# Sample token sets at other head steps, and VectorE's count a head earlier, in a two-layer decoder step

## The diff under test

The token sets 0 to 7 start in the steps 0, 1, 2, 3, 5, 6, 8, 9 instead of 0 to 7. All four pieces of a set and their readers move with it: each condition on `s` becomes a look-up in `PAST_STEP`. Step 4 has no `turn_past`, step 7 neither; steps 8 and 9 have one. The window scores (`qbc`) of a sample stay in step `b`. The partial logits (`md`, `part_logits`) move from step 10 to step 11, behind the last set's sums, and the last matmuls wait for ScalarE's copy of set 7's `ol`. On VectorE the count of head `s - 1` moves from behind the maxima of head `s` to ahead of them.

```
+PAST_STEP = (0, 1, 2, 3, 5, 6, 8, 9)
 WINDOW_STEP = (8, 9, 10)
+PART_STEP = 11
...
 (TensorE; the plan of banks, ScalarE and VectorE alike)
-                    if s < NB:
-                        turn_past(s)
+                    if s in PAST_STEP:
+                        turn_past(PAST_STEP.index(s))
                     if 1 <= s <= 2 * NH:
                         turn_probs(s - 1)
-                    if 1 <= s <= NB:
-                        score_past(s - 1)
+                    if s - 1 in PAST_STEP:
+                        score_past(PAST_STEP.index(s - 1))
...
-                    if 2 <= s < NB + 2:
-                        turn_past_probs(s - 2)
-                    if 3 <= s < NB + 3:
-                        mix_past(s - 3)
+                    if s - 2 in PAST_STEP:
+                        turn_past_probs(PAST_STEP.index(s - 2))
+                    if s - 3 in PAST_STEP:
+                        mix_past(PAST_STEP.index(s - 3))
...
-                    if s == WINDOW_STEP[2]:
+                    if s == PART_STEP:
                         turn("md", parts=[(mxs, 128, NB, 0), (dens, 128, NB, 128)])
...
+                        wait_moved(pe, "ol", NB - 1)
                         o = begin("olT")
...
 (VectorE)
                 for s in range(2 * NH + 2):
-                    if s < 2 * NH:
-                        o = read("S", s)
...
                     u = s - 1
                     if NH <= u < 2 * NH:
                         dve.wait_ge(exp_ready, u + 1)
...
                         e.then_inc(cnt_ready, 1)
-                    if 1 <= s <= NB:
-                        past_max(s - 1)
+                    if s < 2 * NH:
+                        o = read("S", s)
...
+                    if s - 1 in PAST_STEP:
+                        past_max(PAST_STEP.index(s - 1))
```

More of the change, by code:

```diff
@@ L79, in job_plan @@
             jobs.append((("S", s), "V"))
-        if s < NB:
-            jobs += [(("cT", s, g), "A") for g in range(4)] + [(("rT", s), "A")]
+        if s in PAST_STEP:
+            b = PAST_STEP.index(s)
+            jobs += [(("cT", b, g), "A") for g in range(4)] + [(("rT", b), "A")]
         if 1 <= s <= 2 * NH:
             jobs.append((("PT", s - 1), "A"))
-        if 1 <= s <= NB:
-            jobs.append((("SC", s - 1), "A"))
+        if s - 1 in PAST_STEP:
+            jobs.append((("SC", PAST_STEP.index(s - 1)), "A"))
         if s < NB:
@@ L89, in job_plan @@
             jobs.append((("O", s - 2), "V"))
-        if 2 <= s < NB + 2:
-            jobs.append((("PP", s - 2), "A"))
-        if 3 <= s < NB + 3:
-            jobs.append((("ol", s - 3), "A"))
-        if s in WINDOW_STEP:
-            jobs += [((("mx",), "V"), (("mb",), "V"), (("md",), "V"))[WINDOW_STEP.index(s)]]
+        if s - 2 in PAST_STEP:
+            jobs.append((("PP", PAST_STEP.index(s - 2)), "A"))
+        if s - 3 in PAST_STEP:
+            jobs.append((("ol", PAST_STEP.index(s - 3)), "A"))
+        if s in WINDOW_STEP[0:2]:
+            jobs += [((("mx",), "V"), (("mb",), "V"))[WINDOW_STEP.index(s)]]
+        if s == PART_STEP:
+            jobs += [(("md",), "V")]
         if s == WINDOW_STEP[2] + 1:
@@ L1153, in _ @@
                 for s in range(2 * NH + 2):
-                    if s < NB:
+                    if s in PAST_STEP:
+                        b = PAST_STEP.index(s)
                         for g in range(4):
-                            o = read("cT", s, g)
-                            if s >= 1 and g == 0:
-                                act.wait_ge(product, NUM["SC", s - 1] + 1)
+                            o = read("cT", b, g)
+                            if b >= 1 and g == 0:
+                                act.wait_ge(product, NUM["SC", b - 1] + 1)
                             act.copy(cT[:, g, :], o[:, 0:512]).then_inc(moved_a, 1)
-                        o = read("rT", s)
+                        o = read("rT", b)
                         act.copy(rT.rearrange("p g k -> p (g k)"), o[:, 0:512]).then_inc(moved_a, 1)
@@ L1171, in _ @@
                         act.copy(probT[:, (s - 1) % 2, :], o[:, 0:384]).then_inc(moved_a, 1)
-                    if 1 <= s <= NB:
-                        b = s - 1
+                    if s - 1 in PAST_STEP:
+                        b = PAST_STEP.index(s - 1)
                         o = read("SC", b)
@@ L1180, in _ @@
                         act.nop().then_inc(lexp_ready, 1)
[L1181 to L1186, removed]
+                    if s - 2 in PAST_STEP:
+                        b = PAST_STEP.index(s - 2)
+                        o = read("PP", b)
+                        act.copy(PPs[:, b % 2, :, :].rearrange("p c k -> p (c k)"), o[:, 0:512]).then_inc(moved_a, 1)
+                    if s - 3 in PAST_STEP:
+                        b = PAST_STEP.index(s - 3)
+                        o = read("ol", b)
+                        act.copy(olr[:, b, :], o[:, 0:LAT]).then_inc(moved_a, 1)
                     if s == WINDOW_STEP[1]:
@@ L1598, in _ @@
                         e.then_inc(cnt_ready, 1)
-                    if 1 <= s <= NB:
-                        past_max(s - 1)
+                    if s < 2 * NH:
+                        o = read("S", s)
+                        dve.tensor_tensor(prob[:, s % 2, :], o[:, 0:384], mbias if s < NH else cbias, ALU.add).then_inc(moved_v, 1)
+                        wait_moved(dve, "S", s)
+                        for i, c0 in ((0, 0), (1, 128)):
+                            step(dve.tensor_reduce(nmx[:, s, i:i + 1], prob[:, s % 2, c0:c0 + 128 * (i + 1)], AX, ALU.max))
+                        settle()
+                        dve.tensor_scalar(nmx[:, s, :], nmx[:, s, :], -SA if s < NH else -SB, None, ALU.mult).then_inc(nmx_ready, 1)
+                    if s - 1 in PAST_STEP:
+                        past_max(PAST_STEP.index(s - 1))
                     if s < NB:
```

3 lines of the change are left out of this document (2 added, 1 removed).

## The program it belongs to

```
s = (q_nope·k_nope + q_rope·k_r) * scale ; masked to the past
p = softmax(s) ; o = p @ v
```

```
s_past = q_lat · past_c + q_rope · past_r ; s_new = q_lat · c_new + q_rope · kr_new
o_lat  = softmax([s_past, s_new]) @ [past_c, c_new]
```

## Baseline

| | us |
|---|---|
| median of 3 runs (2623.07 to 2625.31) | 2624.11 |
| the profiled execution | 2624.88 |
| its span, first to last instruction | 2623.3 |
| head loop of layer 0 (121.85 to 256.30) | 134.45 |
| head loop of layer 1 (1423.00 to 1559.78) | 136.78 |
| TensorE busy, of the span | 2453.7 (94%) |
| VectorE busy | 1621.5 (62%) |
| ScalarE busy | 1299.0 (50%) |

### One profiled run, no edit

How to read it: one execution, slowest core, us unless ns; L and a number is a source line. 1 busy time by engine, 2 the same in 40 slices (tenths; PEclk the granted TensorE clock), 3 DMA queues, 4 the chain that set the end, 5 groups by cost and what they waited for, 6 DMA issues and landing times.

```text
span 2623.3 us, 46433 instructions
## 1 busy us (share of the span) xinstructions
PE 2453.7 (94%) x17162; PEld 2100.0 (80%) x17162; DVE 1621.5 (62%) x3830; ACT 1299.0 (50%) x2860; POOL 105.6 (4%) x140
## 2 busy tenths in 40 slices
PE   6987899999999999999889878999999999999997
PEld 3564489999999988778645545799999999887785
DVE  2365247775677777767534641577756777776676
ACT  1342223545766666666413421245457666666664
POOL 2100010000000000000011000100000000000000
PEclk9997899999999999999988968999999999999998
DMA  7431226667555557666473312366665555676663
GB/s 231 147 127 66 81 99 224 241 234 252 192 208 191 209 196 242 219 196 194 127 240 130 116 65 81 114 233 244 246 234 196 199 207 195 204 238 221 196 193 128
DMA packets 143189, 482.43 MB, mean 184 GB/s; under 512 B 25282, under 2 KB 52224, under 8 KB 138862
## 3 DMA queue, kind: packets, MB, share of 16 engines
q1 hardware_dynamic: 132478, 439.11, 49.6%
q0 software_dynamic: 10496, 40.42, 4.4%
HBM read 476.20 MB, written 104.21 MB: 221 GB/s over the span
## 4 chain that ended last, share of the span: by engine, by line
PE 90%; DVE 5%; issue 1%; DMA 1%; ACT 1%; SPq 0%; POOL 0%; DVEq 0%; POOLq 0%; ACTq 0%
PE ps L992 28%; PE ps L1038 26%; PE ps L712 13%; PE ps L982 8%; PE ps L1004 4%; PE ps L703 4%; PE ps L721 1%; DMA region<-in_w_in 1%; PE ps L830 1%; PE ps L968 1%; PE ps L860 1%; PE ps L833 1%; PE ps L846 0%; DMA region<-in_cache_k_rope,pidx 0%; DVE big L1360 0%
## 5 line engine op out<-in xcount | busy, mean ns | idle before, releaser
L992 PE MATMUL ps<-parts_hw,parts_uv 128*128 128x256 f32 x6144 | 801.2, 287 | 9.1 <-DVE parts_uv L1816 9.1
L992 PEld LDWEIGHTS ps<-parts_hw,parts_uv 128*128 128x128 f32 x6144 | 754.8, 192 | 10.2 <-issue 10.0
L1038 PE MATMUL ps<-parts_uv,parts_hw 128*128 128x512 f32 x3072 | 705.5, 392 | 11.6 <-DVE parts_hw L1884 8.2
L1038 PEld LDWEIGHTS ps<-parts_uv,parts_hw 128*128 128x128 f32 x3072 | 579.4, 189 | 139.9 <-issue 15.4
L1880 DVE TENSOR_TENSOR parts_uv<-region,parts_uv 128x512 fp32r<-128x512 f32 x512 | 351.7, 691 | 196.1 <-ACT parts_uv L1303 195.8
L1303 ACT CAST parts_uv<-region 128x512 fp32r<-128x512 f32 x512 | 317.8, 622 | 248.7 <-PE ps L1038 247.5
L1816 DVE TENSOR_TENSOR parts_uv<-ps,parts_uv 128x512 fp32r<-128x512 f32 x512 | 329.5, 686 | 163.7 <-ACT parts_uv L1244 160.2
L1244 ACT CAST parts_uv<-ps 128x512 fp32r<-128x512 f32 x512 | 278.9, 599 | 1.5 <-PE ps L982 1.5
L1267 ACT ACTIVATE big<-ps 128x256 f32<-128x256 f32 (+26 forms) x256 | 129.7, 507 | 279.8 <-PE ps L992 279.8
L982 PE MATMUL ps<-ident,region 128*128 128x128 f32 x2048 | 265.5, 273 | 1.4 <-ACT big L1235 1.4
L712 PE MATMUL ps<-region 128*128 128x264 f32 (+3 forms) x832 | 234.1, 442 | 6.7 <-DMA region<-in_w_in 6.0
(11 more groups left out here) (273 smaller groups left out, 1937.1 us busy)
## 6 DMA issues: line engine op xcount, KB each, us to landing
region<-in_peer_u SPq DMA_DIRECT2D x256, 512.0 KB, 3.9
region<-in_peer_v SPq DMA_DIRECT2D x256, 512.0 KB, 4.3
out<-in_state_win_k SPq DMA_DIRECT2D x16, 1536.0 KB, 8.9
out<-in_state_win_v SPq DMA_DIRECT2D x16, 1536.0 KB, 8.5
out<-in_state_win_k SPq DMA_DIRECT2D x16, 1534.5 KB, 9.1
out<-in_state_win_v SPq DMA_DIRECT2D x16, 1534.5 KB, 7.4
region<-in_peer_wq SPq DMA_DIRECT2D x8, 2048.0 KB, 8.2
region<-in_w_in SPq DMA_DIRECT2D x6, 1536.0 KB, 7.8
```

The costliest lines, as they stand in the source:

```text
L992: mm = pe.matmul(ps[:, 4 + j % 2, 0:SEQ], uT[j % 2][a][:, 128 * c:128 * c + 128], hp[b][:, c, :], start=(c == 0 and n == 0), stop=(c == KD ...
L1038: mm = pe.matmul(ps[:, 2 * half + t, :], wp[j % UN][a][:, 128 * t:128 * t + 128], vp[j % 2][b][:, 512 * half:512 * half + 512], start=(j = ...
```

## A guess before measuring

TensorE was taken to bound both head loops; a layer becomes 94.75 us work + 14.5 waits + 12.2 clock loss = 121.4. Saving 13.0 and 15.4, together 28.4, from 2624.1 gives 2596 us, range 2583 to 2612.

## On the chip

The kernel now needs 0.93% less time.

The changed kernel takes 2599.82 us, the median of four runs (2598.45 to 2601.05), beside 2624.11 before (also four runs, 2623.07 to 2625.31): a ratio of 0.9907 with a 95% interval of 0.989 to 0.9924. It is 24.3 us faster; 28.4 were forecast, and 2599.8 lies inside 2583 to 2612. The profiled execution took 2600.58 us (span 2599.0).

The account below looks back on a forecast made before the run.

Parts of the forecast that it names:

- The rope wait: Step 5, TensorE's wait for the rope gather of the second four token sets: 5.5 us goes, with 1.8 to spare.
- the prediction's first rival: VectorE's queue gives nothing back; only the rope's wait and the clock behind it go: 14 us, 2610 us, chance 0.10.
- The keys: Set 5's window keys, queued behind values waiting for `ol` of set 1, come late: new TensorE waits of 2.7 us.
- the wait for head 6: TensorE's wait for VectorE's count of head 6: 6.8 us of VectorE's work against 3.5 of TensorE's, 3.3 us.
- The count's waits: Dilated heads: TensorE waits for VectorE's count 3.3, 3.2, none, 1.8, 2.0 for heads 6 to 10, last 1.1 us.
- Costed at nothing: Step 10's count behind ScalarE's exponential, under 1 us without cover; second half of output weights, estimated 5 us to load.
- The rule of the Trainium skill that was weighed: Transfers share the DMA engines whoever issues them, so loads released by step 4 could hold up the gather's last bytes.
- The clock: Both head loops: time lost to TensorE's low clock, 12.2 us a layer, bounds 5.1 and 25.8.
- The stretch at the loop's end: Low-clock stretch ending the head loop, taken to remain: 6.78 us of work, 3.4 lost.
- The prediction's 3.4 behind the waits of heads 6 and 7: Clock loss: half of the 6.23 us stretch put behind each of the two waits of 3.2 and 3.3, 3.4 together.
- 2.0 were put for the window mix: Low-clock stretch around the window mix, 7.98 us of work behind a late count: half its loss left, 2.0 us.
- the worth given to the placement: Sets in steps 8 and 9 give TensorE 2.4 us of transposes beside which VectorE works; argued against the first rival.

Follow-up runs that it names:

- Experiment 3: Kernel before, with each rope gather of sets 4 to 7 asked for when its own buffer quarter is free and waited for by itself: 2610.72 us.
- experiment 2: Changed kernel with the count put back behind the maxima, so only token sets and partial logits are moved: 2614.17 us.
- the eleven kernels of the table: The kernel before, the changed kernel and the follow-up kernels 1 to 9: medians from 2574.89 to 2624.11 us.
- kernel 8: Kernel before, token sets in steps 0 to 7, with each rope gather asked for early and the count ahead of the maxima: 2595.06 us.
- experiment 1: Kernel before with only the count of head s-1 put ahead of the maxima of head s: 2613.51 us.
- kernels 4 and 9: Keys put ahead of the values in SP's load list: 4 against the changed kernel, 2586.61 us; 9 against kernel 8, 2602.11 us.
- experiment 5: Changed kernel with throwaway transposes of the identity in TensorE's waits, some 100 a layer: 2585.13 us.
- kernels 4 and 6: Kernel 4, 2586.61 us; 6 is kernel 4 with the new token's part of the window scores in step 0, not step 7: 2586.04 us.
- kernel 4: Changed kernel with the keys of sets 4 to 7 put ahead of the values in SP's load list: 2586.61 us.

## Looking back

### Why the prediction was right

**The rope wait.** Step 5 was put at 162.1 and began at 161.94; the gather no longer waits. Experiment 3 prices it: 15.3 us with its clock, where the prediction's first rival had 14. The moved sets alone, which take it away too and make keys late, gave 11.6 (experiment 2), all of it waits and none of it clock.

**The keys.** Set 5's were put at 170.3 and came at 170.69; `O` of head 3 was put at 175.6 and began at 175.71; TensorE waited 1.70 and 1.56 where 2.7 were put, partly in step 5, as said. Missed were set 6's keys, 0.88 us late at 180.74. They make the wait for head 6 4.19 us in layer 0 where 3.3 were put; in layer 1, where they were in time, it was 3.26.

**The count's waits**, put and measured in layer 0 / layer 1: head 7 3.2, 3.40 / 3.40; head 8 none, none; heads 9 and 10 1.8 and 2.0, 1.71 and 1.99 / 1.71 and 2.00; the last 1.1, 1.06 / 1.06. All waits: 14.5 put, 15.6 and 14.9 measured.

**Costed at nothing.** The count behind the exponential in step 10 had 0.67 us to spare. The second half of the output weights came in time, though a half took 9.2 us from request to landing where 5 were estimated: its 32 matmuls follow without a bracket.

```profile
273.47 14.00 PE L717 MATMUL ps<-region,big 128*128 128x512 f32 x32
```

The rule of the Trainium skill that was weighed (DMA: Bandwidth & Descriptors, "Issuing engines are not separate DMA queues") did no harm here: TensorE's wait in step 5 ended with VectorE's read of a bank, at 167.70, and not with the gather. How far the loads that step 4 releases held up the gather ahead of that, no row shows.

**The clock.** 12.2 us a layer were put, 12.6 and 13.5 measured. The sum was right and its places were not, so that it came out is in part luck. (The four stretches of layer 0 make 11.6 of the 12.6. The prediction's 3.4 behind the waits of heads 6 and 7 should by its own rule have been 3.1, half of 6.23.) The stretch at the loop's end, put at 3.4, is not there in layer 0; the one from 223.12 into the window mix holds 8.83 us of work, 4.4 lost, where 2.0 were put for the window mix and 1.7 for the two waits before it. What lies behind the waits of 3.40 and 4.19 lost 5.5 (half of 3.60 and 7.45) where 3.4 were put. Over the eleven kernels of the table this term went from 2.4 to 20.3 us a loop, and the prediction had no step that tells behind which waits the clock falls.

**The missing 4.1 us** (28.4 against 24.3): waits 1.5 over both loops, clock 1.7, and 0.8 outside the loops.

**What the runs correct** is the worth given to the placement, not the number. Against its first rival the prediction held that TensorE gets 2.4 us of transposes in steps 8 and 9 to work on beside VectorE. They do shorten the waits that the prediction named: head 7's is 3.40 in the changed kernel and 4.65 in kernel 8, which lacks them, and head 8's is gone. But step 7 gave its set away, and the wait for head 6, put at 3.3 and measured at 4.19 and 3.26, is none in kernel 8. The two nearly cancel: 23.8 us for the count in the changed kernel, 22.1 in kernel 8; and without the count's edit 32.3 in experiment 2, 33.5 before. So that rival's claim on the placement holds, with 2614 measured for the sets alone where it had 2610, and its neglect of the count's edit does not (experiment 1, 12.3 us). Experiment 8 shows the whole gain without the moved sets. The gain is the rope wait and the count; the moved sets took the first away and brought late keys with them. Once the keys come early, which the change did not see to, kernels 4 and 9 differ by 15.5 us, mostly clock.

### What to carry to other kernels

Where moving work away from a late transfer makes a step shorter, look at once for the next load in the same list: here another order of a few loads in that list was worth a further 15 us beside the 24 of the change. Price a wait of TensorE at its length and, as a possible addition, at work done at half the clock behind it; equal waits here had it and had it not. Where the wait can't be removed, transposes of nothing in it are worth trying. When two edits come together, run each alone: the sum here was right, while the moved sets by themselves were worth less than asking for the ropes earlier, which moves no instruction of the loop (11.6 against 15.3 us).

### What was not expected of the hardware

- Throwaway work made the program faster. With 100 more transposes a layer the granted clock in the loops went from 0.89 to 0.98 and 0.93, and the time fell by 16.6 us. The Trainium skill (TensorE: Matmul & The Clock Gate, "HAM oscillation — how this bites in real kernels") ties the low level to long idle gaps of TensorE between its matmuls; the trace agrees behind the waits of 4.19 and 3.40 us. The runs show the fall behind shorter waits too, of 1.99 us in the changed kernel and of 1.06 in layer 1 of experiment 5.
- Waits do not cover all. The stretch in the first steps (136.33 to 139.70 in the changed kernel, 0.53) has no wait in front of it, and filling did not remove it. It stands in step 1 or 2 of 20 of the 22 loops; in layer 0 of kernels 4 and 6 it is missing, though TensorE's work in these steps is the same. And the same wait in the same code did both: in kernel 4 TensorE waits 1.71 us for the count of head 9, and the scores behind it ran at half the clock in layer 0 and at the full one in layer 1:

```profile
207.76 0.90 PE L708 MATMUL ps<-ident,region 128*128 128x128 f32 x3 [1.71 <-DVE den L1595]
208.59 1.94 PE L835 MATMUL ps<-region,big 128*32 128x512 f32 x8
...
1495.35 0.55 PE L708 MATMUL ps<-ident,region 128*128 128x128 f32 x3 [1.71 <-DVE den L1595]
1495.83 1.07 PE L835 MATMUL ps<-region,big 128*32 128x512 f32 x8
```

  What went before was not the same: the wait for head 7 was 3.40 us in layer 0 and 0.41 in layer 1. Whether that decides it was not tested.

- With that goes a spread: kernels 4 and 6, with waits of 1.7 to 3.4 us, lie over some 11 us from run to run, the changed kernel over 2.6. The mean clock goes with it: in kernel 4's runs from 0.959 (2588.9 us) to 0.965 (2578.2), in kernel 6's from 0.959 (2587.6) to 0.965 (2576.2). Behind which waits it fell is known only for the profiled runs, and why the changed kernel, with waits as long, does not spread is open.
